# Routing on unscaled logits, constant products in TensorE's waits, and a last gate cut into finer columns

### What is the reference?

```python
def hierarchical_moe(h, w_router_group, w_router_expert, w_exp_gate, w_exp_up, w_exp_down):
    ht = h.reshape(b * s, dm)
    grp_probs = jax.nn.softmax(ht @ w_router_group, axis=-1)          # 4 groups
    grp_w, grp_idx = lax.top_k(grp_probs, 1)
    exp_logits = jnp.einsum('td,gde->tge', ht, w_router_expert)       # 8 experts in each
    sel = jnp.take_along_axis(exp_logits, grp_idx[:, :, None], axis=1)[:, 0]
    top_v, top_i = lax.top_k(sel, TOP_K_EXPERT)                       # 2 of 8
    top_w = jax.nn.softmax(top_v, axis=-1) * grp_w
    ...
    for g in range(N_EXPERT_GROUPS):
        act = jax.nn.silu(hg) * hu * combine[:, g, :, None]
        y = y + jnp.einsum('tef,efd->td', act, w_exp_down[g])

x = x + hierarchical_moe(rmsnorm(x, norm_moe[i]), ...)
ple_gate = jax.nn.sigmoid(rmsnorm(x, norm_ple[i]) @ w_ple_gate[i])    # 1024 x 1024
x = x + ple_gate * (p[i] @ w_ple_proj[i])
return rmsnorm(x, norm_final)
```

### What does the change do?

Five things. The routing reads its logits unscaled from PSUM; the token's scale comes in only for the exponentials, and the five steps that make the combining weights move behind the selection and the count of passes. TensorE is given products of constants whose results nobody reads: two wide ones after x1 has been moved to PSUM, one before and one after the first gather (`keep_busier`), and eight narrow ones in every batch between the two halves of the down product (`keep_busy`). The four products with a zero column that closed the scatter's sums are gone, and `batch_done` takes the place of `moe_done`. The second tile's gate is made in pieces of 512, 256 and 256 columns. The second tile's first half is multiplied by the gain on VectorE ahead of time and scaled by ScalarE (`final_scaled`) beside VectorE's second half.

```diff
--- before.py
+++ after.py
@@ -154,7 +154,6 @@
         actT = take(F // P, P)
         ysb = take(D)
         selwT = take(NT, P)
-        zero = take(P)
         take = region(COLS - (BATCH - 1) * UNIT, COLS)
         dn_w = [dn_first, [take(BATCH // 2, D) for _ in range(3)]]
         take = region(high_pre, COLS)
@@ -346,6 +345,16 @@
                 sems[name] = ctx.enter_context(nc.semaphore("s_" + name))
             return sems[name]
 
+        def ssq_of(t, i):
+
+            at = 26 if i == 2 else 20 + 2 * t + i
+            return stat_a[:, at:at + 1]
+
+        def gate_bank(t, lo):
+
+            return 0 if t and lo == 768 else 2 * t + lo // 512
+
+        LAST_PIECES = ((0, 512), (512, 768), (768, 1024))
         GATE_MMS = 2 * KD * len(PRODUCTS)
 
 
@@ -427,7 +436,7 @@
             for n in range(K_UNIT, GATE_UNIT):
                 unit(n, n % RING)
             sp.wait_ge(S("ya_out"), NT)
-            sp.dma_start(neg_sb, neg).then_inc(S("ld_neg"), 16)
+            sp.dma_start(neg_sb, neg).then_inc(S("ld_crw"), 16)
             load_down(0, 0, 1, True, (2,))
             for n in range(GATE_UNIT, MERGE_UNIT + RING):
                 if n == GATE_UNIT + 3:
@@ -492,7 +501,10 @@
             for t in range(NT):
                 for hf in range(2):
                     cols = slice(hf * 512, (hf + 1) * 512)
-                    sp.wait_ge(S("out_ready"), 2 * t + hf + 1)
+                    if t and hf == 0:
+                        sp.wait_ge(S("final_scaled"), 1)
+                    else:
+                        sp.wait_ge(S("out_ready"), 2 * t + hf + (1 - t))
                     sp.dma_start(out[0, t * P:(t + 1) * P, cols], x1[:, t, cols]).then_inc(S("out_stored"), 16)
             sp.wait_ge(S("out_stored"), 16 * 2 * NT)
 
@@ -926,11 +938,22 @@
                     pe.wait_ge(S("x1T_kept"), 1)
                 m = mm(ps[:, 5, 0:36], x1T[:, k, P:2 * P], wr[:, k], start=k == 0, stop=k == KD - 1)
             m.then_inc(S("logits_out"), 1)
-            pe.wait_ge(S("filled"), 4)
             for t in range(NT):
                 for hf in range(2):
                     m = mm(ps[:, 2 * t + hf], ident, x1[:, t, hf * 512:(hf + 1) * 512], start=True, stop=False, skip_group_check=True)
             m.then_inc(S("x1_moved"), 1)
+
+            def keep_busy(bank, count):
+
+                for _ in range(count):
+                    mm(ps[:, bank, 0:P], C("ones"), C("ones"), start=True, stop=True)
+
+            def keep_busier(bank, count):
+
+                for _ in range(count):
+                    mm(ps[:, bank], C("ones"), c_all[:, 0:512], start=True, stop=True)
+
+            keep_busier(7, 2)
             pe.wait_ge(S("mask_ready"), 1)
             chosen = rt[:, :, EG:36]
             mm(ps[:, 6, 0:E], C("before"), chosen[:, 0], start=True, stop=True)
@@ -948,8 +971,11 @@
                 m.then_inc(S("gath_out"), 1)
 
             pe.wait_ge(S("h2_ready"), NT)
+            pe.wait_ge(S("route_exp"), 2)
+            keep_busier(5, 1)
             pe.wait_ge(S("sel_ready"), 1)
             gather(0, 0)
+            keep_busier(5, 1)
             pe.sem_inc(S("gu_quarter"), 8)
             for name in ("ysb0_ready", "ysb1_ready", "batch_done"):
                 pe.sem_inc(S(name), 1)
@@ -992,6 +1018,8 @@
                         pe.wait_ge(S("actT_ready"), done + 1)
                         pe.wait_ge(S("gath0_ready"), 2 * done + 3)
                         for f in range(F // P):
+                            if f:
+                                keep_busy(6, 8)
                             pe.wait_ge(S(f"dn_landed{q}{f}"), 32 * (trip + 1))
                             for hf in range(2):
                                 for e in range(BATCH):
@@ -1005,11 +1033,8 @@
                             pe.wait_ge(S(f"ysb{hf}_ready"), done + 2)
                             for t in range(NT):
                                 m = mm(ps[:, 2 * t + hf], selwT[:, t], ysb[:, hf * 512:(hf + 1) * 512],
-                                       start=False, stop=False, skip_group_check=True)
+                                       start=False, stop=True, skip_group_check=True)
                         m.then_inc(S("batch_done"), 1)
-            for j in range(4):
-                m = mm(ps[:, j, 0:1], zero, c_all[:, 0:1], start=False, stop=True, skip_group_check=True)
-            m.then_inc(S("moe_done"), 1)
 
 
             pe.wait_ge(S("ld_ple"), 32)
@@ -1030,17 +1055,21 @@
             for t in range(NT):
                 pe.wait_ge(S("h3T_ready"), 2 * t + 2)
                 pe.wait_ge(S("h3T_low"), 2 * t + 2)
-                order = [(j, hf) for j in range(WPG_PIECES) for hf in range(2)]
                 if t:
-                    order.sort(key=lambda x: x[1])
-                for j, hf in order:
+                    order = [(j, 2 * piece[0] // D, *piece) for piece in LAST_PIECES for j in range(WPG_PIECES)]
+                else:
+                    order = [(j, hf, hf * 512, (hf + 1) * 512) for j in range(WPG_PIECES) for hf in range(2)]
+                for j, hf, lo, hi in order:
+                    if (t, j, lo) == (1, 0, 768):
+                        pe.wait_ge(S("gate_ready"), 1)
                     name, value = wpg_low(j)
                     pe.wait_ge(S(name), value)
                     w = wpg_parts(j)
                     for kk in range(KD // WPG_PIECES):
                         k = j * KD // WPG_PIECES + kk
                         for wp, hp in PRODUCTS:
-                            m = mm(ps[:, 2 * t + hf], h3T_parts[hp][:, k, t * P:(t + 1) * P], w[wp][:, kk, hf * 512:(hf + 1) * 512],
+                            m = mm(ps[:, gate_bank(t, lo), lo - hf * 512:hi - hf * 512], h3T_parts[hp][:, k, t * P:(t + 1) * P],
+                                   w[wp][:, kk, lo:hi],
                                    start=k + wp + hp == 0, stop=k == KD - 1 and hp == 1)
                     if j == WPG_PIECES - 1:
                         m.then_inc(S("gate_out"), 1)
@@ -1280,7 +1309,8 @@
             a.wait_ge(S("route_max"), 1)
             for t in range(NT):
 
-                A(rt[:, t, 0:EG], rt[:, t, 0:EG], ACT.Exp, bias=stat[:, 16 + t:17 + t], accum_out=stat_a[:, 4 + t:5 + t])\
+                A(rt[:, t, 0:EG], ps[:, 4 + t, 0:EG], ACT.Exp, bias=stat[:, 16 + t:17 + t], scale=stat[:, t:t + 1],
+                  accum_out=stat_a[:, 4 + t:5 + t])\
                     .then_inc(S("route_exp"), 1)
             a.wait_ge(S("route_second"), 1)
             A(stat_a[:, 6:8], stat[:, 20:22], ACT.Exp).then_inc(S("route_exp"), 1)
@@ -1321,7 +1351,7 @@
             a.wait_ge(S("gu_quarter"), passes * (4 * NBATCH) + 8)
             wpg_high(0)
             do(A(stat_a[:, 24:25], eps[:, 0:1], ACT.Sqrt))
-            a.wait_ge(S("moe_done"), 1)
+            a.wait_ge(S("batch_done"), passes * NBATCH + 1)
             copy(x1[:, 1], ps[:, 2:4].rearrange("p b n -> p (b n)")).then_inc(S("x2_kept"), 1)
             for j in range(1, WPG_PIECES):
                 wpg_high(j)
@@ -1336,29 +1366,37 @@
             for t in range(NT):
                 sd(x1[:, t], 8 + t, junk)
             for t in range(NT):
-                def open_half(hf):
-                    a.wait_ge(S("gate_out"), 2 * t + hf + 1)
+                pieces = LAST_PIECES if t else ((0, 512), (512, 1024))
+
+                def open_piece(i):
+                    lo, hi = pieces[i]
+                    at = 2 * t * 512 + lo
+                    a.wait_ge(S("gate_out"), 2 * t + i + 1)
                     a.wait_ge(S("rstd_ready"), 3 + t)
-                    A(gate[:, t, hf * 512:(hf + 1) * 512], ps[:, 2 * t + hf], ACT.Sigmoid, scale=stat[:, 8 + t:9 + t]).then_inc(
+                    A(gate[:, t, lo:hi], ps[:, gate_bank(t, lo), at % 512:at % 512 + hi - lo], ACT.Sigmoid, scale=stat[:, 8 + t:9 + t]).then_inc(
                         S("gate_ready"), 1)
 
-                def square_half(hf):
-                    cols = slice(hf * 512, (hf + 1) * 512)
-                    a.wait_ge(S("x3_ready"), 2 * t + hf + 1)
-                    A(junk[:, cols], x1[:, t, cols], ACT.Square, accum_out=stat_a[:, 20 + 2 * t + hf:21 + 2 * t + hf])\
+                def square_piece(i):
+                    cols = slice(*pieces[i])
+                    a.wait_ge(S("x3_ready"), 2 * t + i + 1)
+                    A(junk[:, cols], x1[:, t, cols], ACT.Square, accum_out=ssq_of(t, i))\
                         .then_inc(S("half_ssq"), 1)
 
-                open_half(0)
-                if t == NT - 1:
-                    square_half(0)
-                open_half(1)
+                for i in range(len(pieces)):
+                    open_piece(i)
+                    if t and i < 2:
+                        square_piece(i)
                 do(A(stat_a[:, 24:25], eps[:, 0:1], ACT.Sqrt))
-                if t < NT - 1:
-                    square_half(0)
-                square_half(1)
+                if t:
+                    square_piece(2)
+                else:
```

(68 more changed lines are left out.)

### What did one profiled run look like?

One profiled execution on the slowest core, in us unless ns is written; L12 is line 12 of the kernel. 1 busy time (PEld: TensorE's weight loads), 2 busy tenths in 40 slices (PEclk: granted clock), 3 DMA queues, 4 the chain that ended last, 5 costly groups with the idle time before them and its releaser, 6 DMA issues.

```text
span 650.7 us, 9855 instructions
## 1 busy us (share of the span) xinstructions
PE 595.2 (91%) x4082; PEld 451.2 (69%) x4082; DVE 264.4 (41%) x434; ACT 225.4 (35%) x342; POOL 102.2 (16%) x81
## 2 busy tenths in 40 slices
PE   6999999999999999999999999799999987776895
PEld 5887889789889999998888888434443432322474
DVE  4259862633625435547462573511111111010283
ACT  2522234232212543626566535321212202100484
POOL 1000061250305000035456900000000000000000
PEclk9999999999999999999999999799999999897998
DMA  8634110000114846657243999899999999999901
GB/s 311 229 118 142 66 64 2 25 40 2 64 66 140 312 166 260 218 236 260 73 187 122 395 359 352 337 403 423 422 421 421 422 421 423 421 421 422 388 3 64
DMA packets 23076, 156.57 MB, mean 241 GB/s; under 512 B 2688, under 2 KB 2816, under 8 KB 4608
## 3 DMA queue, kind: packets, MB, share of 16 engines
q1 hardware_dynamic: 23040, 156.06, 60.9%
HBM read 155.00 MB, written 1.05 MB: 240 GB/s over the span
## 4 chain that ended last, share of the span: by engine, by line
PE 66%; SPq 16%; DMA 5%; DVE 5%; POOL 3%; issue 2%; ACT 2%; DVEq 0%; ACTq 0%
SPq L412 10%; PE ps L523 7%; PE ps L822 6%; SPq L420 5%; PE ps L590 5%; PE ps L801 5%; PE ps L777 5%; PE ps L505 4%; DMA mem_high<-wd 4%; PE ps L1043 3%; PE ps L909 3%; PE ps L969 3%; PE ps L672 3%; PE ps L656 3%; PE ps L946 2%
## 5 line engine op out<-in xcount | busy, mean ns | idle before, releaser
L1056 ACT ACTIVATE mem_low<-ps 128x512 f32<-128x512 f32 (+1 forms) x94 | 52.4, 586 | 144.8 <-PE ps L656 36.8
L969 PE MATMUL ps<-mem_low,mem_high 128*32 128x512 f32 x512 | 65.6, 641 | 12.9 <-DMA mem_low<-wgu 12.2
L1389 POOL TENSOR_TENSOR part<-mem_low,part 128x512 fp32r<-128x512 f32 x40 | 55.2, 1380 | 132.5 <-ACT part L1056 130.2
L822 PE MATMUL ps<-part 128*128 128x256 f32 x384 | 50.3, 286 | 0.0
L969 PEld LDWEIGHTS ps<-mem_low,mem_high 128*32 128x32 f32 x512 | 14.4, 113 | 48.7 <-issue 33.7
L946 PEld LDWEIGHTS ps<-mem_high 128*128 128x128 f32 x264 | 32.2, 195 | 22.4 <-issue 22.4
L822 PEld LDWEIGHTS ps<-part 128*128 128x128 f32 x384 | 47.2, 191 | 0.0
L1056 ACT ACTIVATE mem_high<-ps 128x512 f32<-128x512 f32 (+2 forms) x41 | 21.0, 512 | 73.9 <-PE ps L998 32.0
L1056 ACT ACTIVATE part<-mem_low 128x2048 fp32r<-128x2048 f32 x22 | 41.9, 1905 | 13.1 <-DMA mem_low<-stream 13.1
L590 PE MATMUL ps<-mem_high,mem_low 128*128 128x256 f32 x192 | 45.8, 384 | 0.0
L1382 POOL TENSOR_TENSOR mem_low<-mem_low,mem_high 128x512 f32<-128x512 f32 x20 | 27.0, 1368 | 116.7 <-ACT mem_low L1056 107.5
(11 more groups left out here) (260 smaller groups left out, 942.2 us busy)
## 6 DMA issues: line engine op xcount, KB each, us to landing
mem_low<-wgu SPq DMA_DIRECT2D x64, 1024.0 KB, 24.7
mem_low<-stream SPq DMA_DIRECT2D x41, 1024.0 KB, 5.0
mem_high<-wd SPq DMA_DIRECT2D x16, 1024.0 KB, 25.7
mem_low<-wd SPq DMA_DIRECT2D x16, 1024.0 KB, 22.0
mem_low<-wpg SPq DMA_DIRECT2D x4, 1024.0 KB, 25.9
mem_high<-crw SPq DMA_DIRECT2D x1, 1280.0 KB, 14.7
mem_low<-xT SPq DMA_DIRECT2D x4, 256.0 KB, 4.3
mem_low<-xtok SPq DMA_DIRECT2D x1, 1024.0 KB, 7.2
```

The costliest lines, as they stand in the source:

```text
L822: m = mm(ps[:, 6 if u else 7, c * T:(c + 1) * T], w_parts[part_slot(n)][wp][:, k, c * P:(c + 1) * P], hT_parts[hp][:, k], start=k + p == 0 ...
L969: m = mm(ps[e * SLOTS:(e + 1) * SLOTS, 6], hg[:, k, e * SLOTS:(e + 1) * SLOTS], gu_w[q][j][e // 2][:, e % 2, k % 2], start=k == 0, stop=k ...
L1056: return A(o, i, ACT.Copy, scale=scale)
L1389: ins = Pg.tensor_tensor(low[:, cs], whole[:, cs], high[:, cs].bitcast(F32), ALU.subtract)
```

### What were the times without the change?

| | |
|---|---|
| median of three runs | 652.42 us (652.1 to 652.93) |
| the profiled execution, its time and its span | 652.51 us, span 650.7 us |
| TensorE, VectorE, ScalarE busy | 595.2, 264.4, 225.4 us |
| granted TensorE clock, whole span | 0.984 |
| DMA engines' mean busy share and rate, whole span | 241 GB/s of 156.57 MB |
| routing: VectorE's chain on the chain that ended last, from the first read of the logits to the first selection's end | 407.58 to 415.23 us |
| expert batches, from the first gather to the last scatter's end | 415.37 to 611.30 us |

### What was expected?

The prediction took weight loads to bound the expert batches. Its terms, -2.9 us for the gap, +0.2 for the last batch and -0.7 for the end, summed to -3.4 us: 649.0 us, range 647.3 to 650.6 us.

### What happened to the run time?

Change in run time: -0.35%.

The changed kernel takes 649.74 us (median of 20 runs, 648.06 to 651.16), the kernel before 651.9 us beside it (20 runs). The ratio is 0.9965, 95% interval 0.9957 to 0.9972: 1.8 to 2.8 us faster, a small change that is clear of the noise. The profiled execution took 652.51 us before (span 650.74 us) and 649.75 us after (span 647.97 us): the first is 0.6 us above its kernel's median, so differences read from the two traces are a little larger than those of the medians.

A forecast was written before the change was run, and what follows sets the result against it.

The forecast's parts named there:

- The step that the weight loads bound the expert batches, and that one wait holds them back: Expert batches: DMA engines full from 440 us; from 420 us they idle 2.6 us until the first quarter's products end.
- The step that the wide constants keep the clock up and the shorter routing takes 1.4 us off, together 4 us and more than the gap: First batch's first quarter: ends about 4 us earlier, so the gap in the loads closes, -2.6 to perhaps -2.9 us.
- The step that the narrow constants (eight 128-column products in each batch) cost 1.0 us in the last batch and the four missing closing products give 0.8 us: Last batch: narrow products leave about 1.0 us on the path, dropped closing products take 0.8 us off; together +0.2 us.
- The step that the last two multiplies side by side give 0.7 us: Kernel's end: two final multiplies, 1.42 us one after the other, become one beside a ScalarE step, -0.7 us.

### Why the time fell, and why by less than predicted

**The main cause** is the idle time of the DMA engines at the start of the expert batches. The two lines of the stretch from 414 to 430 us, before and after (the last three numbers are the granted TensorE clock, the mean busy share of the DMA engines, and GB/s):

```profile
414.00:430.00 16.00, 14.55 (x102) 7.08 (x101) 4.24 (x18) 3.81 (x6) 0.00 (x0) 0.79 0.81 320
```

```profile
414.00:430.00 16.00, 15.09 (x116) 7.71 (x115) 5.38 (x22) 4.90 (x10) 0.00 (x0) 1.00 1.00 398
```

Before, they idled 3.0 us (share 0.81), because the next weights may only be loaded when TensorE has used the first quarter of the first batch's gate and up weights; after the change they idle none (share 1.00). From 440 us on they run full in both kernels at 421 to 422 GB/s until the last weights, so what follows moves by about this gap: ScalarE could take up the first piece of the gate's weights at 611.43 us before and at 608.80 us after. The Trainium skill, page "HBM Reference", section "Specifications (TRN2)", puts a core that streams alone at about 425 GB/s, bounded by its 16 DMA engines; the trace agrees, with 421 to 422 GB/s at a share of 1.01. Two runs show the cause. With the old routing and without the wide constants (the four 512-column products of constants that keep TensorE busy ahead of and around the first gather), but with all else of the change, the ratio to the kernel before was 0.9999 (0.9986 to 1.0012): the gain is gone. With the change whole, but these loads held back until TensorE had used one more quarter, it was 1.0002 (0.9988 to 1.0016), though TensorE ended the first quarter at 418.75 us as early as in the changed kernel: the gain goes through the loads.

**The step that the weight loads bound the expert batches, and that one wait holds them back: right.** That is what these two runs show. The gap was put at 2.6 to 2.9 us, and the landing moved by 2.63 us.

**The step that the wide constants keep the clock up and the shorter routing takes 1.4 us off, together 4 us and more than the gap: right in direction, the routing's term too large.** The granted clock from 414 to 430 us rose from 0.79 to 1.00. From the logits to the first quarter's end it is 10.80 instead of 14.22 us, 3.4 us less: the quarter took 1.85 instead of 3.58 us and the gather before it 0.89 instead of 2.06 us, as forecast or better, but the way from the logits to the gather fell only from 7.88 to 7.20 us, 0.7 us instead of 1.4. With the new routing and no wide constants it was 6.67 us, 1.2 us less: the constants keep the clock up, but all four stand on the chain that ended last themselves, for 3.5 us, and the way to the gather is 0.5 us longer with them. Each means is nearly enough alone: the wide constants put into the kernel before gave 0.9974 (0.9961 to 0.9987) with 0.8 us of idle time left, the changed kernel without them 0.9972 (0.9960 to 0.9984) with 1.0 us left. Alone they give 1.7 and 1.8 us, together 2.3 us: they do not add, since they close the same gap.

**The step that the narrow constants (eight 128-column products in each batch) cost 1.0 us in the last batch and the four missing closing products give 0.8 us: wrong in both terms, though the two nearly cancel.** The chain that ended last does run through the narrow constants, yet neither term moves the gate products. TensorE's second half of the last down product was indeed 0.8 us later with the narrow constants (603.90 us, without them 603.11 us), but the gate products started at 618.22 us with them and at 618.23 us without. They start 9.4 us after ScalarE has taken up the first gate weights, with the closing products or without: 611.43 to 620.80 us before, 608.80 to 618.22 us after, 611.69 to 621.12 us with the old routing and no wide constants. A second chain ends at the same time as TensorE's way through the last batch: ScalarE, behind that landing, makes the high part of the weights, loads a table and copies the second tile, and in the kernel without the narrow constants TensorE waits for this copy until 613.70 us. What TensorE saves in the last batch is lost to that wait. No run has the closing products alone put back; that they are worth nothing is read from the 9.4 us.

**The step that the last two multiplies side by side give 0.7 us: wrong; the new end gave about 0.2 us, as its stores were left out of the sum.** From the first gate product to the end of the span it is 29.94 us before and 29.75 us after. The parts, in us (gaps of 0.02 to 0.03 us between them left out):

| | before | after | |
|---|---|---|---|
| gate products, first to last | 22.13 | 22.45 | +0.32 |
| from there to the scale's reciprocal | 3.90 | 3.41 | -0.49 |
| last multiplies | 1.42 | 0.75 | -0.67 |
| from there to the end of the span | 2.45 | 3.10 | +0.65 |

The multiplies gave what was forecast, but then both halves were ready at once, and their two stores of 256 KB had to go one behind the other. Before, the first store could be issued while VectorE multiplied the second half. The stores in the trace, before and after:

```profile
DMA to landing us min/median/max: 2.0/2.0/2.0
```

```profile
DMA to landing us min/median/max: 2.0/2.0/2.3
```

After the change the last store is issued at 645.2 us, 0.3 us after its data, since SyncE issues the two in turn at 0.33 to 0.43 us each, and the longest of the four stores takes 2.3 us instead of 2.0 us. The later issue and the longer transfer are together 0.6 of the 0.65 us, if the longest is the last one, which the view does not say. The Trainium skill, page "SBUF — State Buffer", section "Can I just issue two DMAs to hit both halves?", says that all DMAs of a kernel land on the same 16 engines and that two concurrent ones serialize; the trace agrees as far as the 2.3 us against 2.0 us show it.

**The size.** Forecast were -3.4 us, from -2.9 for the gap, +0.2 for the last batch and -0.7 for the end. In the two traces it is -2.63 for the gap, +0.05 from the landing to the gate products and -0.18 for the end, together the 2.76 us by which the two profiled executions differ; the ratio's interval gives 1.8 to 2.8 us. The direction and the main cause were right; the sum was too large mainly by the end. That the time itself came as near to the forecast as it did (649.74 against 649.0 us) is in part luck: the kernel before, timed again beside the changed one, took 651.9 us and not the 652.42 us from which the sum set out. No run was made for the end alone: its 0.2 us is read from traces, in which the four runs with the new end whose gate products stand in the chain have 29.7 us there and the two with the old end 29.9 us.

### What carries over to other kernels?

When loads bound a stage, look for the one moment in it at which the DMA engines wait for a buffer, and price every change of the compute engines by that gap first (here 3.0 us): two means that close the same gap do not add, and what exceeds it is lost. Products that only keep the clock up stand in the engine's way themselves, so count their time against what the clock gives. At the end of a kernel, count the stores with the compute: here splitting the last step between two engines made both stores ready at once, and the second came behind the first. Before charging or crediting a term on one engine, see whether a second chain of the same length (here ScalarE's behind a landing) ends beside it: the chain that ended last shows only one of the two.

### What did the runs show of the hardware that was not expected?

In the run without the narrow constants the granted clock fell to 0.50 from 408 to 411 us, although TensorE had been busy for all of each stretch since 404 us. These are its stretches of one microsecond (busy time of PE, PEld, DVE, ACT, POOL; granted clock, DMA share, GB/s):

```profile
406.00:407.00 1.00, 1.00 (x11) 1.00 (x11) 0.29 (x2) 0.84 (x1) 0.00 (x0) 1.00 1.00 410
407.00:408.00 1.00, 1.00 (x8) 0.91 (x8) 0.15 (x1) 1.00 (x2) 0.00 (x0) 0.86 0.97 377
408.00:409.00 1.00, 1.00 (x2) 0.34 (x1) 0.83 (x6) 0.98 (x2) 0.00 (x0) 0.50 0.96 393
409.00:410.00 1.00, 1.00 (x2) 0.34 (x1) 0.85 (x5) 0.65 (x1) 0.00 (x0) 0.50 1.18 442
410.00:411.00 1.00, 1.00 (x3) 0.36 (x2) 0.88 (x4) 0.00 (x0) 0.00 (x0) 0.50 0.90 279
```

The changed kernel in the same place:

```profile
408.00:409.00 1.00, 1.00 (x5) 0.52 (x5) 0.66 (x4) 0.98 (x2) 0.00 (x0) 1.00 1.07 442
```

Moving x1 into PSUM took 5.21 us there instead of 3.51 us. Up to that point its instructions are those of the changed kernel, which kept 1.00 in all these stretches, so a TensorE that the profile shows as busy did not hold the higher clock in every execution. What made the difference stays open.
